# Expert weights of a mixture-of-experts layer stored in DRAM block by block in the order of the loads

## What was changed

On the host the three expert arrays are rearranged once, so that each 1 MB half is one contiguous block in DRAM, with the 8 KB of each partition in one piece. Before, a gate or up half had four pieces of 2 KB per partition, and a down half two pieces of 4 KB. In the last down block (j = 6) the blocks are column halves of the output instead of row halves of the hidden width, each with all four row chunks; when such a half is needed by row halves, two pieces of 4 KB are read, and `down_at` gives the matmuls the new places in SBUF. The SBUF layout of all other halves stays, and so do the number, the size and the order of the loads.

```diff
+def down_at(j, k, s):
+    return s * D + k * 512 if j == FT - 1 else k * D + s * 512
...
             def half(e, kind, j, h, s):
                 e1 = bass.ds(e, 1)
-                if kind == "D":
-                    src = e_down[0, e1, j * 512 + h * 256:j * 512 + (h + 1) * 256, :]
-                    src = src.rearrange("e (k p) n -> p (e k) n", p=P)
-                    dst = ring[:, s * HW:(s + 1) * HW].rearrange("p (k n) -> p k n", k=2)
+                w = {"G": e_gate, "U": e_up, "D": e_down}[kind]
+                dst = ring[:, s * HW:(s + 1) * HW]
+                if kind == "D" and j == FT - 1:
+                    src = e_down[e1, j, :, :, h * D:(h + 1) * D].rearrange("e c p n -> p (e c) n")
+                    sp.dma_start(dst.rearrange("p (c n) -> p c n", c=2), src).then_inc(raw_in[s], 16)
                 else:
-                    w = e_gate if kind == "G" else e_up
-                    src = w[0, e1, h * 512:(h + 1) * 512, j * 512:(j + 1) * 512]
-                    src = src.rearrange("e (k p) n -> p (e k) n", p=P)
-                    dst = ring[:, s * HW:(s + 1) * HW].rearrange("p (k n) -> p k n", k=4)
-                sp.dma_start(dst, src).then_inc(raw_in[s], 16)
+                    sp.dma_start(dst, w[e1, j, h, :, :].rearrange("e p n -> p (e n)")).then_inc(raw_in[s], 16)
...
             def last_down(e, h, s, first, count):
-                row = (FT - 1) * 512 + first * P
-                src = e_down[0, bass.ds(e, 1), row:row + count * P, h * 512:(h + 1) * 512]
-                dst = ring[:, s * HW:s * HW + count * 512].rearrange("p (k n) -> p k n", k=count)
-                sp.dma_start(dst, src.rearrange("e (k p) n -> p (e k) n", p=P)).then_inc(raw_in[s], 16)
+                src = e_down[bass.ds(e, 1), FT - 1, h, :, first * 512:(first + count) * 512].rearrange("e p n -> p (e n)")
+                sp.dma_start(ring[:, s * HW:s * HW + count * 512], src).then_inc(raw_in[s], 16)
...
+def expert_tiles(name, w):
+    if name == "moe_w_down":
+        rows_ = w[0].reshape(NE, FT, 2, 2, P, D).transpose(0, 1, 2, 4, 3, 5).reshape(NE, FT, 2, P, HW)
+        columns = w[0].reshape(NE, FT, 4, P, 2, 512)[:, FT - 1:].transpose(0, 1, 4, 3, 2, 5).reshape(NE, 1, 2, P, HW)
+        return np.concatenate([rows_[:, :FT - 1], columns], axis=1)
+    return w[0].reshape(NE, 2, 4, P, FT, 512).transpose(0, 4, 1, 3, 2, 5).reshape(NE, FT, 2, P, HW)
```

More of the change, by code:

```diff
@@ L2607, in product @@
                     steps = [(hh[:, j % 2, 2 * h + k, :], hl[:, j % 2, 2 * h + k, :], psum[4 + s],
-                              (k * D + s * 512), j == 0 and h == 0 and k == 0, j == FT - 1 and h == 1 and k == 1)
+                              down_at(j, k, s), j == 0 and h == 0 and k == 0, j == FT - 1 and h == 1 and k == 1)
                              for k in range(2) for s in range(2)]
@@ L2692, in first_product @@
                             ins = mm(psum[4 + s2][t:t + 32, :], h0[:, j % 2, 2 * h + c, :],
-                                     w[:, c * D + s2 * 512:c * D + s2 * 512 + 512], start=j == 0 and h == 0, stop=j == FT - 1 and h == 1)
+                                     w[:, down_at(j, c, s2):down_at(j, c, s2) + 512], start=j == 0 and h == 0, stop=j == FT - 1 and h == 1)
                 else:
@@ L2806, in wide_down @@
                     pe.wait_ge(wide_hid, tail_at(FT - 1))
-                at_ = [(s, c, c * D + s * 512) for s in range(2) for c in range(2)]
+                at_ = [(s, c, down_at(j, c, s)) for s in range(2) for c in range(2)]
                 for n, (s, c, o) in enumerate(at_):
@@ L2819, in wide_down @@
                         ins = mm(psum[OUT_TAIL[s]][c:c + 32, :], hb[j][:, 2 * h + n, c - n * TAIL:c - n * TAIL + 32],
-                                 weights(q)[:, n * D + s * 512:n * D + s * 512 + 512], start=opens, stop=closes)
+                                 weights(q)[:, down_at(j, n, s):down_at(j, n, s) + 512], start=opens, stop=closes)
                 ins.then_inc(unit_done, 1)
@@ L3005 @@
     for name in _INS:
-        a = _np.ascontiguousarray(inputs[name])
+        a = _np.asarray(inputs[name])
+        if name in ("moe_w_gate", "moe_w_up", "moe_w_down"):
+            a = expert_tiles(name, a)
+        a = _np.ascontiguousarray(a)
         arrays[f"in_{name}_dram"] = a
```

## The program it belongs to

```python
def swiglu(t, w_gate, w_up, w_down):
    return (jax.nn.silu(t @ w_gate) * (t @ w_up)) @ w_down

def moe_swiglu(h, w_router, b_router, w_gate, w_up, w_down):
    ...
    top_vals, top_idx = lax.top_k(logits, TOP_K)
    top_w = jax.nn.softmax(top_vals, axis=-1)
    gates = jnp.sum(jax.nn.one_hot(top_idx, N_EXPERTS, dtype=F32) * top_w[..., None], axis=1)
    out = jnp.zeros((nb * ns, d), F32)
    for e in range(N_EXPERTS):
        out = out + gates[:, e:e + 1] * swiglu(t, w_gate[e], w_up[e], w_down[e]).astype(F32)
```

## Baseline

| | before |
|---|---|
| time, median of 3 runs | 1437.87 us (1436.76 to 1438.77) |
| span of the profiled execution | 1434.0 us |
| TensorE matmul busy | 1321.4 us, 92% of the span |
| VectorE busy | 840.1 us, 59% |
| ScalarE busy | 649.7 us, 45% |
| moved by DMA | 463.7 MB in 233107 packets, mean 323 GB/s |
| loads of expert weights | 112 gate and 112 up of 1 MB, 109 down of 1 MB, 6 down of 512 KB |

### Its profile

One profiled execution on the slowest core, in us unless ns is written; L12 is line 12 of the kernel. 1 busy time (PEld: TensorE's weight loads), 2 busy tenths in 40 slices (PEclk: granted clock), 3 DMA queues, 4 the chain that ended last, 5 costly groups with the idle time before them and its releaser, 6 DMA issues.

```text
span 1434.0 us, 21881 instructions
## 1 busy us (share of the span) xinstructions
PE 1321.4 (92%) x8867; PEld 945.1 (66%) x8867; DVE 840.1 (59%) x1156; ACT 649.7 (45%) x783; POOL 216.9 (15%) x251
## 2 busy tenths in 40 slices
PE   6997899999989888869999999999999979889985
PEld 3775899999966885437885788788844535344431
DVE  5698557666688454038884988798733324142401
ACT  3556645545511452137772877577523333232301
POOL 0783016562169000000000000000000000000000
PEclk9999999999979999989999999999999999999998
DMA  9963657666738478999999999999999999999996
GB/s 332 316 240 136 209 177 238 215 231 206 250 132 277 136 244 338 393 396 393 394 396 387 393 393 396 387 395 396 395 356 386 396 388 395 388 401 387 399 395 253
DMA packets 233107, 463.70 MB, mean 323 GB/s; under 512 B 18335, under 2 KB 57767, under 8 KB 232999
## 3 DMA queue, kind: packets, MB, share of 16 engines
q1 hardware_dynamic: 231463, 461.55, 87.8%
q10 hardware_dynamic: 1536, 0.68, 0.2%
HBM read 461.15 MB, written 1.05 MB: 322 GB/s over the span
## 4 chain that ended last, share of the span: by engine, by line
PE 68%; DMA 13%; DVE 7%; POOL 5%; ACT 3%; SPq 2%; issue 1%; ACTq 0%; POOLq 0%; DVEq 0%
PE bank L2256 12%; PE bank L2619 8%; PE bank L2622 8%; PE bank L2625 8%; PE bank L2850 5%; DMA ring<-in_moe_w_gate_dram 5%; DMA ring<-in_moe_w_up_dram 4%; PE bank L2432 4%; PE bank L2795 2%; DVE bank L1593 2%; DMA ring<-in_moe_w_down_dram 2%; PE bank L2844 2%; PE bank L2819 2%; DMA ring<-in_mod_w_dram 1%; PE bank L2772 1%
## 5 line engine op out<-in xcount | busy, mean ns | idle before, releaser
L1922 DVE TENSOR_TENSOR wlo<-ring,whi 128x2048 fp32r<-128x2048 f32 x126 | 286.8, 2290 | 78.5 <-PE bank L2625 40.9
L1234 ACT ACTIVATE whi<-ring 128x2048 fp32r<-128x2048 f32 x126 | 241.6, 1919 | 119.7 <-PE bank L2622 64.2
L2042 DVE TENSOR_TENSOR wlo<-ring,whi 128x2048 fp32r<-128x2048 f32 x42 | 95.6, 2291 | 170.9 <-ACT whi L1318 162.1
L1511 DVE TENSOR_TENSOR ring_lo<-ring,ehi 128x2048 fp32r<-128x2048 f32 x45 | 106.3, 2361 | 62.0 <-ACT ehi L1002 62.0
L1318 ACT ACTIVATE whi<-ring 128x2048 fp32r<-128x2048 f32 x42 | 80.1, 1914 | 127.9 <-DMA ring<-in_moe_w_up_dram 62.8
L2619 PE MATMUL bank<-whi,xe_hi 128*128 128x512 f32 x336 | 133.2, 396 | 4.3 <-ACT whi L1234 3.6
L2622 PE MATMUL bank<-whi,xe_lo 128*128 128x512 f32 x336 | 132.3, 394 | 0.3 <-DVE wlo L1922 0.3
L2850 PE MATMUL bank<-ring,xs 128*32 128x512 f32 x896 | 103.3, 608 | 12.4 <-DMA ring<-in_moe_w_gate_dram 7.1
L2625 PE MATMUL bank<-wlo,xe_hi 128*128 128x512 f32 x336 | 90.3, 391 | 0.0
L1002 ACT ACTIVATE ehi<-ring 128x2048 fp32r<-128x2048 f32 x45 | 85.5, 1903 | 0.7 <-PE bank L2432 0.7
L2850 PEld LDWEIGHTS bank<-ring,xs 128*32 128x32 f32 x896 | 29.5, 112 | 80.3 <-issue 80.2
(11 more groups left out here) (467 smaller groups left out, 2439.0 us busy)
## 6 DMA issues: line engine op xcount, KB each, us to landing
ring<-in_moe_w_gate_dram SPq DMA_DIRECT2D x112, 1024.0 KB, 14.5
ring<-in_moe_w_up_dram SPq DMA_DIRECT2D x112, 1024.0 KB, 14.3
ring<-in_moe_w_down_dram SPq DMA_DIRECT2D x109, 1024.0 KB, 14.0
ring<-in_mod_w_dram SPq DMA_DIRECT2D x24, 2048.0 KB, 9.7
ring<-in_ffn_w_gate_dram SPq DMA_DIRECT2D x11, 1024.0 KB, 6.5
ring<-in_ffn_w_up_dram SPq DMA_DIRECT2D x11, 1024.0 KB, 9.0
ring<-in_ffn_w_down_dram SPq DMA_DIRECT2D x11, 1024.0 KB, 5.0
ring<-in_conv_w_pw_dram SPq DMA_DIRECT2D x8, 1024.0 KB, 12.9
```

Source lines behind the costliest of these rows:

```text
L1234: act.activation(whi[:, n % HI_SLOTS, :], ring[:, s * HW:(s + 1) * HW], ACT.Copy).then_inc(hi_ready, 1)
L1511: v.tensor_tensor(lo, w, hi.bitcast(F32), ALU.subtract).then_inc(elo_ready, 1)
L1922: v.tensor_tensor(wlo[:, n % LO_SLOTS, :], ring[:, s * HW:(s + 1) * HW], whi[:, n % HI_SLOTS, :].bitcast(F32), ALU.subtract).then_inc(lo_r ...
L2042: v.tensor_tensor(wlo[:, w % LO_SLOTS, :], ring[:, s * HW:(s + 1) * HW], whi[:, w % HI_SLOTS, :].bitcast(F32), ALU.subtract).then_inc(wlo_ ...
```

## A guess before measuring

It took full DMA engines with TensorE close behind as the bound, so a faster stream wins only TensorE's idle time. Terms of 4, 2, 18 and 1 us made 25 us off 1437.9: 1413 us, between 1397 and 1431 us.

## Measured

| | before | after |
|---|---|---|
| time, median | 1438.32 us (1436.76 to 1440.6) | 1426.13 us (1423.42 to 1428.02) |
| span of the profiled execution | 1434.0 us | 1426.3 us |
| DMA packets | 233107 | 132882 |

The account below looks back on a forecast made before the run.

Parts of the forecast that it names:

- Larger packets stream faster: Weight stream, 545 to 1411 us: 8 KB packets estimated at 410 to 420 GB/s, about 5% over the mean.
- the stretch from 545 to 632 us: First expert and start of the second wait for loads; 5% of 87 us, 4 us saved.
- its way to a slower time: Megabyte blocks spread worse over engines or memory, 380 GB/s: stream 25 us longer, 1463 us; chance of slower 0.04.
- TensorE bounds the narrow experts: From 640 to 1100 us TensorE bounds: at most its 2.3 idle us, say 2 us saved.
- The ring builds up a lead for the mixed item: Ring fills further ahead by 1100 us; 1100 to 1400 us saves 15 us plus some lead, 18 us, cap 22.
- the last loads: Last down loads at the end, 16.3 us from issue to landing: 1 us saved.

## Review

### Why the prediction was wrong

**The main cause.** The faster stream is worth 22.5 us (1437.6 against 1415.1 us, old and new layout of the expert weights, both with the router's weights laid out for 128 packets). The changed kernel keeps 12.2 us of it, because its 8 KB packets hold back the small load of the router's weights (1024 pieces of 32 bytes) and bias, on which the choice of experts waits. Relaid in one piece of 256 bytes per partition, the router's weights gave back 11.0 us in the changed kernel (1426.1 to 1415.1 us) and nothing in the kernel before (1437.6 against 1437.5 us).

**Larger packets stream faster: right, and undersized.** The forecast took 410 to 420 GB/s, and from it about 5% over the mean, from two stretches of the trace before. Its fit was better than what was made of it: worked out again, a fixed time per packet through both stretches gives about 421 GB/s at 8 KB, which is 7 to 8% over the mean of 390 to 393. Measured with the DMA engines never idle: 387 GB/s for 2 KB, 409 for 4 KB, 420 for 8 KB, so 8.5% for gate and up. With each megabyte of gate and up in one block of DRAM but 2 KB packets the kernel took 1439.4 us, no faster than before. It is the packet. The Trainium skill, page "DMA: Bandwidth & Descriptors", section "Why small descriptors are slow (HBM only)", has a fixed cost of about 3 cycles per packet on top of 32 bytes a cycle, and 32 bytes of descriptor beside the data; an estimate by that page, with one descriptor for each packet, is 4.6% between 2 KB and 8 KB. The direction agrees, the size does not: the runs show nearly twice as much, and the measurement decides. The page's table also puts the least transfer for line rate at 512 bytes; here 2 KB packets still ran 8% below 8 KB ones.

**The missing step: what else waits in the DMA engines at that time.** The prediction priced the stretch from 545 to 632 us, in which the first expert and the start of the second wait for loads, at 4 us saved, and assumed that it would begin when it had begun before. The saving came (81.5 to 77.0 us), but the stretch began late. From the issue of the router's load to the first expert's product it took 26.1 us before and 36.0 us after, a loss of 9.9 us. Two rows of one chain make up that loss. The wait for the router's loads grew from 8.3 to 16.3 us. And the router's product behind it took 5.5 us for 3.6: TensorE had done 0.16 us of work between 540 and 545 us, and its granted clock there and from 545 to 550 us was 0.69 and 0.62, between its two levels of 2.4 and 1.2 GHz, where the kernel before had 1.00 during the product. With 4 KB packets it was the same, 5.3 us for the product after a wait of 10.6 us. And while the choice of experts was late, the DMA engines had nothing to load: done with the preload at 551 us, they moved almost nothing until 565 us, where the kernel before had about 5 us with little or nothing to move.

The profile before held the warning: an 8.26 us wait for a load of 32 KB, beside a queue full of preloads. The forecast had no rival for it; its way to a slower time was a lower rate, which did not happen.

The router's wait grew with the size of the packets it shared the engines with: 8.3 and 8.7 us at 2 KB, 10.6 us at 4 KB, 16.3 us at 8 KB. The trace of the changed kernel shows how. Queue q1 carries the loads of expert weights, q10 the router's weights and bias (1056 packets in all, 160 once they are relaid). From 534 to 542 us (packets, MB, share of the 16 engines):

```profile
q1 hardware_dynamic: 446, 3.27, 97.7%
q10 hardware_dynamic: 445, 0.01, 3.1%
```

In these stretches the two queues moved packet for packet, whatever the size of a packet: 404 against 405 with 4 KB packets from 530 to 534 us, and in the kernel before, with 2 KB, from 529 to 531 us:

```profile
q1 hardware_dynamic: 356, 0.73, 99.1%
q10 hardware_dynamic: 354, 0.01, 11.8%
```

That agrees with the Trainium skill, page "DMA: Bandwidth & Descriptors", section "Queues, rings and completion order": each DMA engine goes round its queues and changes queue only between packets. The page's packet is a group of descriptors; the counts here cannot tell single pieces in turn from equal groups. Not the whole load went that way: from 532 to 534 us the changed kernel moved 508 router packets beside 86 large ones, and why is not known. An estimate: 445 packets are 28 per engine, and 28 packets of 8 KB at 0.31 us each (a sixteenth of 420 GB/s) are 8.7 us, about half of the wait.

**TensorE bounds the narrow experts: right.** Forecast 2 us between 640 and 1100 us, measured 3.0 (from the second expert's first split to the mixed item, 403.3 to 400.3 us).

**The ring builds up a lead for the mixed item: oversized.** Forecast 18 us for the mixed item and 1 us for the last loads, under a cap of 22 us of TensorE's idle time. Measured from the mixed item's first gather to the end: 14.1 us in the changed kernel (399.0 to 384.9 us) and 12.9 us with the router relaid in both. Of the 14.1 us, TensorE's idle time gave 9.9 (37.7 to 27.8 us); the rest is less busy time for nearly as many products, at a granted clock of 0.99 against 0.97. The ring filled, as forecast, but a full ring stops the stream: in the changed kernel the DMA share fell to 0.54 between 1040 and 1060 us, where it was 1.01 before, while SyncE, which issues the loads, waited for slots to be read. The lead is limited by the slots of 1 MB, 12 and then 9 by that time. Afterwards the stream ran at a share of 0.99 again with TensorE idle 16.4 of 300 us, against 22.0 before.

This row of the changed kernel stands for that pause:

```profile
1040.00:1060.00 20.00, 19.77 (x142) 12.96 (x141) 10.49 (x11) 6.70 (x8) 0.00 (x0) 1.00 0.54 215
```

The sum, then: forecast 4 + 2 + 19 = 25 us; measured 4.5 + 3.0 + 14.1 = 21.6 us, less 9.9 us for the router, 11.7 us. The mechanism that was left out (9.9 us) weighed twice as much as the term that was oversized (19 forecast, 14.1 measured).

### What to carry to other kernels

When a bulk stream gets larger packets, look for every small load issued while that stream is queued, and for what waits on it: while both queues are full, each tiny piece can wait for one large packet. Lay such a load out in few pieces along with the stream: the new layout of the expert weights was worth 12 us here without that, and 23 us with it. And a faster stream into a full ring pauses; its gain in a stage bounded by compute is kept only as far as the slots can hold it.

### What the runs showed of the hardware

- Per DMA engine (a sixteenth of the rate) a packet took 84.7 ns at 2 KB, 160.2 ns at 4 KB and 312.1 ns at 8 KB. The steps of 75.5 ns for 2 KB and 151.9 ns for 4 KB agree on 0.037 ns per byte, which leaves about 9 ns fixed per packet. From 4 KB to 8 KB that was still 409 to 420 GB/s, and 9.1 us of the whole kernel (1424.2 against 1415.1 us, router relaid in both; the first of the two is known to about 3 us).
- Two queues with work for the same DMA engines moved packet for packet, 446 of mostly 8 KB against 445 of at most 32 bytes in 8 us, so the queue of small packets got 0.01 of 3.28 MB.
- The order of addresses in DRAM made no gain by itself (gate and up halves): 387 GB/s for 2 KB packets, spread over rows 14 KB apart or lying in one megabyte block.
- A wait that stands on the chain of the profile may cost nothing: the 8.3 us before the router's product went, and the kernel's time stayed (ratio 0.9998), because another input was ready no earlier.
